# Additions of the query rope moved from VectorE to GpSimd in a two-layer decoder step

## Chip, cores and metric

The kernel runs on one core of one Trainium2 chip. The metric is device time in microseconds (us) of one execution; given are the median of several runs and the time of one further execution that was profiled.

## The reference

One inference step of a two-layer decoder trunk in float32: 512 prompt tokens and 8 x 8 sample tokens (576 in all), model width 1024. Layer 0 is multi-head latent attention with a convolutional feed-forward block, layer 1 a gated linear recurrence with another. What matters here are the queries of layer 0, 16 heads with 64 plain and 32 rotary channels:

```python
def apply_rope(x, cos, sin):
    half = x.shape[-1] // 2
    x1 = x[..., :half].astype(jnp.float32)
    x2 = x[..., half:].astype(jnp.float32)
    return jnp.concatenate([x1 * cos - x2 * sin, x1 * sin + x2 * cos], axis=-1).astype(x.dtype)

q = (cq @ w_uq).reshape(b, t, N_HEADS, QK_NOPE + QK_ROPE)
q_nope = rmsnorm(q[..., :QK_NOPE], g_qn)
q_rope = apply_rope(rmsnorm(q[..., QK_NOPE:], g_qr), cos[:, None], sin[:, None])
```

Afterwards keys and values are made from the latent rows (w_uk, w_uv), the prompt attends to itself, the samples to 2048 cached tokens each, and the feed-forward and recurrent layers follow. They are the larger part of the time and are not touched.

## The kernel before

Activations lie transposed: channels on the 128 partitions, the 576 tokens along the free axis. Each product is made in three passes of float32 parts: high weights times high and low activations (lines 200 and 201), low weights times high activations (line 203). Weights come as tiles of 128x1024. For each tile t SyncE issues the load, ScalarE makes the high half (`split_hi`, line 171), GpSimd the low half (`split_lo`, line 194, one subtraction with both inputs in SBUF), and TensorE uses both. There are four tile slots. GpSimd's order of work is written out by hand in its block (lines 2351 to 2377).

The query projection (`uq_pe`, `uq_act`, `uq_dve`) has twelve slices p = 0 to 11, two in a tile: tiles 7 to 11 (UQ0 = 7) for p = 0 to 9 and tile 14 for p = 10 and 11. The two key tiles UK0, UK1 (12, 13) are split by `uk_low` (lines 648, 649), the two value tiles UV0, UV1 (15, 16) by `split_lo`, and the output tiles begin with WO0 = 17. Slices 1, 4, 6 and 9 hold rope channels of four heads each (`ROPES`); the other eight hold plain channels.

For each slice TensorE makes the product, VectorE copies it out of PSUM (`uq_evacuate`, line 757), ScalarE squares it (line 729), TensorE sums the squares (`uq_sum`, line 232 through a helper), ScalarE makes the inverse root (lines 290, 292), and VectorE scales. A plain slice needs two scalings of 64 partitions (line 766). A rope slice is scaled at line 772, TensorE rotates it (`uq_rotate`, line 232 again), VectorE multiplies by the cosine (`uq_cos`, line 781) into `qt[0]` and the rotated one by the sine (`uq_sin`, line 786) into `qt[1]`, and `uq_place` (line 793) adds the two in four additions of 32x576, one for each head. `qt[0]` and `qt[1]` are shared by the four rope slices, so `uq_cos` of the next one waits (line 780) for the additions of the last. `uq_sum` of slice p, where slice p - 2 is a rope slice, waits for that slice's sine product (line 680), because the two use the same PSUM banks:

```python
if p - 2 in ROPES:
    pe.wait_ge(u_ch, 3 * ROPES.index(p - 2) + 2)
```

VectorE's order in slice p is: copy of p, additions of p - 3 if that is one of the first three rope slices, cosine of p - 2, scaling of p - 1, sine of p - 2. The additions of the last rope slice are already on GpSimd, behind the low half of tile 16.

The value products (`value_block`, lines 847 to 849) wait for the low halves of both value tiles (line 832). TensorE then works on, without long idle times, through the attention of the prompt.

Of the kernel before, what the change touches and what calls it, by code (L numbers as in the profile page):

```python
# [45 lines left out]
DOWN0, UQ0, UK0, UV0, WO0 = 0, 7, 12, 15, 17  # L46
UQ_TILE = [UQ0 + p // 2 if p < 10 else UK0 + 2 for p in range(12)]
# [30 lines left out]
def build(nc, I, O):  # L78
    with ExitStack() as ctx:
# [3 lines left out]
        def sem(name):  # L83
            return ctx.enter_context(nc.semaphore(name))
# [36 lines left out]
        def f32(v):  # L121
            return v.bitcast(F32)
# [29 lines left out]
        w_hi, w_lo, w_lh, w_used = sem("w_hi"), sem("w_lo"), sem("w_lh"), sem("w_used")  # L152
# [38 lines left out]
        def split_lo(pool, t, it=0):  # L191

            pool.wait_ge(w_hi, t + 1 + 4 * it)
            pool.tensor_tensor(wlo[:, t % RING, :], raw[:, t % RING, :], f32(whi[:, t % RING, :]),  # L194
                               ALU.subtract).then_inc(w_lo, 1)
# [80 lines left out]
        def norm_add(pool, i, c):  # L276
            if c == 0:
                return
            pool.wait_ge(n_sq, DC * (i - 1) + c + 1)
            if c >= 2:  # L280
                pool.wait_ge(n_ac, (DC - 1) * (i - 1) + c - 1)
            pool.tensor_tensor(rs[1], rs[1], sq[c % 2], ALU.add).then_inc(n_ac, 1)
# [180 lines left out]
        def down_add(pool, c):  # L463

            pool.wait_ge(d_sq, c + 1)
            if c in (2, 3):
                pool.wait_ge(d_ac, c - 1)
            acc_ = rs[1] if c < 4 else rs[2]
            pool.tensor_tensor(acc_, acc_, d_square[c], ALU.add).then_inc(d_ac, 1)
# [70 lines left out]
        def down_low(dve, c):  # L540
            dve.wait_ge(d_hi, c + 1)
            hi, lo = (cq_hi[:, c, :], cq_lo[:, c, :]) if c < 4 else (ckv_hi[:, c - 4, :], ckv_lo[:, c - 4, :])
            dve.tensor_tensor(lo, down_dst(c), f32(hi), ALU.subtract).then_inc(d_lo, 1)
# [31 lines left out]
        def rope_key(dve):  # L575
            dve.wait_ge(d_rs, 3)
            dve.scalar_tensor_tensor(out=krw[0:DR, 1, :], in0=krw[0:DR, 0, :], scalar=smallg[0:DR, G_KR:G_KR + 1],
                                     in1=krw[0:DR, 3, :], op0=ALU.mult, op1=ALU.mult).then_inc(kr_n, 1)
            dve.wait_ge(kr_n, 1)
            dve.wait_ge(s_cst, 16)  # L580
            dve.tensor_tensor(krw[0:DR, 2, :], krw[0:DR, 1, :], cosT[0:DR, :], ALU.mult).then_inc(kr_c, 1)

        def rope_key_turned(dve):
            dve.wait_ge(kr_rot, 1)
            dve.tensor_tensor(two(krw[0:DR, 3, :]), pair(3)[0:DR], two(sinT[0:DR, :]), ALU.mult).then_inc(kr_c, 1)
            dve.wait_ge(kr_c, 2)
            dve.tensor_tensor(krw_rope[:, :], krw[0:DR, 2, :], krw[0:DR, 3, :], ALU.add).then_inc(kr_ok, 1)
# [7 lines left out]
        def down_store(sp):  # L595
# [15 lines left out]
        u_ln, u_rs, u_n, u_rot, u_ch, u_f = (sem("u_ln"), sem("u_rs"), sem("u_n"), sem("u_rot"), sem("u_ch"),  # L611
                                             sem("u_f"))
# [3 lines left out]
        ROPES = [p for p in range(12) if UQ_CHUNK[p] >= 8]  # L616
# [28 lines left out]
        def uk_low(pool, k):  # L645
            t = UK0 + k
            pool.wait_ge(w_hi, t + 1)
            pool.tensor_tensor(uk[:, 1, k, 0:768], raw[:, t % RING, 0:768], f32(uk[:, 0, k, 0:768]), ALU.subtract)
            pool.tensor_tensor(uk[:, 1, k, 896:1152], raw[:, t % RING, 768:1024], f32(uk[:, 0, k, 896:1152]),
                               ALU.subtract).then_inc(w_lo, 1)  # L650
# [97 lines left out]
        def uq_evacuate(dve, p):  # L748
            a = UQ_ACC[p]
            if p % 2:  # L750
                dve.wait_ge(w_used, UQ_TILE[p] + 1)
            else:
                dve.wait_ge(u_half, p // 2 + 1)
            if p >= 2:
                dve.wait_ge(u_sq, p - 1)
                uq_done(dve, p - 2)
            dve.tensor_copy(two(qraw[:, p % 2, :]), pair(a % 2)).then_inc(acc_free[a % 2], 1)

        def uq_finish(dve, p):
            c, a = UQ_CHUNK[p], UQ_ACC[p]  # L760
            dve.wait_ge(u_rs, p + 1)
            dve.wait_ge(acc_free[a % 2], a // 2 + 1)
            if c < 8:
                for k in range(2):
                    r = slice(DN * k, DN * k + DN)
                    ins = dve.scalar_tensor_tensor(out=qc[0:DN, 2 * c + k, :], in0=qraw[r, p % 2, :],
                                                   scalar=smallg[r, G_QNS:G_QNS + 1], in1=rs[p % 2][r, :],
                                                   op0=ALU.mult, op1=ALU.mult)
                ins.then_inc(u_f, 1)
                return  # L770
            r = ROPES.index(p)
            dve.scalar_tensor_tensor(out=qrn[:, r % 2, :], in0=qraw[:, p % 2, :],
                                     scalar=smallg[:, G_QRS:G_QRS + 1], in1=rs[p % 2],
                                     op0=ALU.mult, op1=ALU.mult).then_inc(u_n, 1)

        def uq_cos(dve, q):
            r = ROPES.index(q)
            dve.wait_ge(u_n, r + 1)
            if r:
                dve.wait_ge(u_ch, 3 * r)  # L780
            dve.tensor_tensor(qt[0], qrn[:, r % 2, :], cosT, ALU.mult).then_inc(u_ch, 1)

        def uq_sin(dve, q):
            r = ROPES.index(q)
            dve.wait_ge(u_rot, r + 1)
            dve.tensor_tensor(two(qt[1]), pair(2 + q % 2), two(sinT), ALU.mult).then_inc(u_ch, 1)

        def uq_place(eng, q):
            r = ROPES.index(q)
            eng.wait_ge(u_ch, 3 * r + 2)  # L790
            for k in range(4):
                part = slice(DR * k, DR * k + DR)
                ins = eng.tensor_tensor(qc[DN:DN + DR, 4 * (UQ_CHUNK[q] - 8) + k, :], qt[0][part, :], qt[1][part, :], ALU.add)
            ins.then_inc(u_ch, 1)

        def uq_dve(dve):
            for p in range(12):
                uq_evacuate(dve, p)
                if p == 1:
                    rope_key_turned(dve)  # L800
                if p - 3 in ROPES[:-1]:
                    uq_place(dve, p - 3)
                if p == 0:
                    rope_key(dve)
                    down_low(dve, 4)
                    down_low(dve, 5)
                if p - 2 in ROPES:
                    uq_cos(dve, p - 2)
                if p:
                    uq_finish(dve, p - 1)  # L810
                if p - 2 in ROPES:
                    uq_sin(dve, p - 2)
            for odd in range(2):
                dve.memset(qs[DN * odd:DN * odd + DN, :, :].rearrange("p (h o) t -> p h o t", o=2)[:, :, 1 - odd, :], 0.0)
            uq_finish(dve, 11)
# [842 lines left out]
        def proj_pool(pool, t0, i):  # L1658
            for d in range(DC):
                split_lo(pool, t0 + d + LEAD)  # L1660
                norm_add(pool, i, d)
# [645 lines left out]
        def _(sp):  # L2307
# [39 lines left out]
            sp.wait_ge(s_x[0], 144)  # L2347
            sp.wait_ge(s_x[1], 32)

        @block.gpsimd  # L2350
        def _(pool):
            pool.wait_ge(w_hi, 1)
            for c in range(0, 1024, 256):
                pool.tensor_tensor(wlo[:, 0, c:c + 256], raw[:, 0, c:c + 256], f32(whi[:, 0, c:c + 256]), ALU.subtract)\
                    .then_inc(w_lh if c < 768 else w_lo, 1)
            for t in range(1, UK0):
                split_lo(pool, t)
                if t - LEAD in (1, 2, 3, 5):
                    down_add(pool, t - LEAD)
            for k in range(2):  # L2360
                uk_low(pool, k)
            for t in range(UQ_TILE[11], WO0):
                split_lo(pool, t)
            pool.wait_ge(w_lo, WO0)
            uq_place(pool, ROPES[-1])
            pool.wait_ge(u_ch, 3 * len(ROPES))
            sample_pool(pool)
            split_lo(pool, WO0 + 3)
            for d in range(DC):
                if d >= 4 - LEAD:  # L2370
                    split_lo(pool, WO0 + d + LEAD)
                norm_add(pool, 1, d)
            ffn_pool(pool, FFN0, 2)
            gw_pool(pool)
            rec_pool(pool)
            proj_pool(pool, OUT0, 3)
            ffn_pool(pool, FFN1, None)
# [118 lines left out]
```

## Time and profile before

| | us |
|---|---|
| median of 3 runs (lowest, highest) | 1963.13 (1960.33, 1964.82) |
| profiled execution, time | 1960.57 |
| its span in the profile | 1958.8 |
| TensorE busy in the span | 1925.7 |
| VectorE, ScalarE, GpSimd busy | 1072.2, 757.8, 702.8 |
| mean granted clock of TensorE | 0.997 |

The span is what the records of the engines cover; the execution's own time is 1.8 us longer. Times within the trace count from the span's start. The queries are made between about 70 and 137 us. A granted clock of 1.00 is 2.4 GHz, one near 0.5 is 1.2 GHz.

### The profile page before, as it was taken

Reading aid. Unit: us, or ns where it says so; the run is one execution under the profiler, and the core shown is the slowest. Engines: PE = TensorE matmul, PEld = TensorE weight load, DVE = VectorE, ACT = ScalarE, POOL = GpSimd, SP = SyncE. Lnnn points to the kernel's source line nnn. Section 1 sums busy time; section 2 is a strip of 40 time slices with the busy share of each in tenths; the row PEclk is TensorE's granted clock in tenths of the full one; section 3 lists DMA queues with packets and bytes.
Section 4 is the critical chain, followed back from the end, with each engine's and each line's share of the span. In section 5 each row is a group of like instructions: output and inputs, shape, how many; then the busy total and the mean of one; then the engine's idle time right before and its main releaser. Section 6 shows DMA issues by size and latency. Waiting matters only on the chain.

```text
span 1958.8 us, 36321 instructions
## 1 busy us (share of the span) xinstructions
PE 1925.7 (98%) x13285; PEld 1847.6 (94%) x13285; DVE 1072.2 (55%) x1844; ACT 757.8 (39%) x1508; POOL 702.8 (36%) x690
## 2 busy tenths in 40 slices
PE   7999999999999999999999999999999999999999
PEld 7886669999999999999999999999999999999998
DVE  3677755565556555468525425428864852542541
ACT  4555555554555555332112112247653211221221
POOL 3340003432223223343433333366544343333331
PEclk9999999999999999999999999999999999999999
DMA  5321101111111110222222222332222232222222
GB/s 148 65 65 36 25 13 43 38 31 47 37 38 34 44 38 14 80 76 86 82 80 86 86 77 85 86 98 76 75 64 86 76 85 86 77 84 86 82 79 91
DMA packets 253078, 131.47 MB, mean 67 GB/s; under 512 B 43073, under 2 KB 250754, under 8 KB 252882
## 3 DMA queue, kind: packets, MB, share of 16 engines
q1 hardware_dynamic: 252802, 129.61, 23.8%
q8 instruction: 77, 1.26, 0.3%
q14 instruction: 43, 0.35, 0.1%
q10 hardware_dynamic: 156, 0.25, 0.0%
HBM read 126.21 MB, written 3.61 MB: 66 GB/s over the span
## 4 chain that ended last, share of the span: by engine, by line
PE 87%; DVE 8%; ACT 2%; issue 2%; DMA 0%; DVEq 0%; ACTq 0%; POOL 0%; POOLq 0%
PE ps L200 18%; PE ps L203 18%; PE ps L201 18%; PE ps L1220 7%; PE ps L1218 7%; PE ps L1219 7%; PE ps L1248 3%; PE ps L1023 2%; PE ps L998 2%; PE ps L1185 2%; DVE arena L1856 1%; PE ps L232 1%; PE ps L1014 1%; DVE arena L2112 1%; DVE arena L1830 1%
## 5 line engine op out<-in xcount | busy, mean ns | idle before, releaser
L200 PE MATMUL ps<-split,whi 128*128 128x288 f32 x3024 | 889.1, 296 | 8.7 <-DVE split L273 3.4
L201 PE MATMUL ps<-split,whi 128*128 128x288 f32 x3024 | 885.2, 295 | 0.0
L203 PE MATMUL ps<-split,wlo 128*128 128x288 f32 x3024 | 856.2, 295 | 0.0
L194 POOL TENSOR_TENSOR wlo<-raw,whi 128x1024 fp32r<-128x1024 f32 x187 | 456.4, 2442 | 613.7 <-ACT whi L171 613.4
L200 PEld LDWEIGHTS ps<-split,whi 128*128 128x128 f32 x3024 | 569.1, 188 | 12.5 <-issue 11.2
L201 PEld LDWEIGHTS ps<-split,whi 128*128 128x128 f32 x3024 | 569.0, 188 | 0.4
L203 PEld LDWEIGHTS ps<-split,wlo 128*128 128x128 f32 x3024 | 556.2, 188 | 0.0
L171 ACT CAST whi<-raw 128x1024 fp32r<-128x1024 f32 x187 | 194.7, 1042 | 375.2 <-DMA raw<-in_ffn_w_up 228.4
L1218 PE MATMUL ps<-split,split 128*128 128x384 f32 x768 | 268.2, 349 | 0.0
L1468 DVE TENSOR_REDUCE ssq<-arena 128x16 f32<-128x1024 f32 x128 | 156.1, 1220 | 186.6 <-ACT arena L1330 186.6
L1220 PE MATMUL ps<-split,split 128*128 128x384 f32 x768 | 257.8, 336 | 0.0
L1219 PE MATMUL ps<-split,split 128*128 128x384 f32 x768 | 257.1, 335 | 0.0
L1330 ACT ACTIVATE arena<-ps 128x384 f32<-128x384 f32 (+1 forms) x384 | 174.6, 456 | 184.6 <-PE ps L1220 181.5
L1375 POOL CAST krT<-split 32x128 fp32r<-32x128 f32 x128 | 36.6, 286 | 456.4 <-DVE split L1363 307.7
L305 DVE TENSOR_TENSOR xT<-xT,ps 128x576 f32 (+1 forms) x56 | 42.2, 754 | 261.7 <-PE ps L203 261.7
L1219 PEld LDWEIGHTS ps<-split,split 128*128 128x128 f32 x768 | 144.7, 188 | 0.0
L1218 PEld LDWEIGHTS ps<-split,split 128*128 128x128 f32 x768 | 144.4, 188 | 0.1
L1220 PEld LDWEIGHTS ps<-split,split 128*128 128x128 f32 x768 | 144.1, 188 | 0.0
L1774 ACT ACTIVATE arena<-arena 128x592 f32<-128x592 f32 x48 | 33.6, 700 | 278.9 <-DVE arena L1844 278.9
L1856 DVE TENSOR_TENSOR arena<-arena,work 128x576 f32<-128x576 f32 x48 | 93.7, 1951 | 1.6
L1697 DVE TENSOR_TENSOR arena<-ps,work 128x288 f32<-128x288 f32 x56 | 25.6, 458 | 96.3 <-PE ps L203 93.4
L1363 DVE TENSOR_TENSOR split<-ps,split 128x256 fp32r<-128x256 f32 (+1 forms) x128 | 57.6, 450 | 26.2 <-ACT split L1275 26.2
(282 smaller groups left out, 2097.1 us busy)
## 6 DMA issues: line engine op xcount, KB each, us to landing
raw<-in_ffn_w_up SPq DMA_DIRECT2D x96, 512.0 KB, 3.8
raw<-in_ffn_w_down SPq DMA_DIRECT2D x48, 512.0 KB, 3.8
arena<-in_cache_ckv SPq DMA_DIRECT2D x128, 128.0 KB, 2.0
raw<-in_rec_w_in SPq DMA_DIRECT2D x16, 512.0 KB, 3.9
raw<-in_attn_w_o SPq DMA_DIRECT2D x8, 512.0 KB, 4.2
raw<-in_rec_w_out SPq DMA_DIRECT2D x8, 512.0 KB, 4.1
raw<-in_attn_w_down SPq DMA_DIRECT2D x7, 512.0 KB, 7.8
raw<-in_attn_w_uq SPq DMA_DIRECT2D x48, 64.0 KB, 2.1
```

The source lines that it names most:

```text
L171: act.copy(whi[:, t % RING, :], raw[:, t % RING, :]).then_inc(w_hi, 1)
L194: pool.tensor_tensor(wlo[:, t % RING, :], raw[:, t % RING, :], f32(whi[:, t % RING, :]), ALU.subtract).then_inc(w_lo, 1)
L200: pe.matmul(o, wh, a, start=first, stop=False)
L201: pe.matmul(o, wh, b, start=False, stop=False)
L203: mm = pe.matmul(o, wl, a, start=False, stop=last)
L1218: pe.matmul(ps[:, j, 0:384], ct(ct_hi, i)[:, k, :], uk[:, 0, k, col], start=(k == 0), stop=False)
L1219: pe.matmul(ps[:, j, 0:384], ct(ct_hi, i)[:, k, :], uk[:, 1, k, col], start=False, stop=False)
L1220: mm = pe.matmul(ps[:, j, 0:384], ct(ct_lo, i)[:, k, :], uk[:, 0, k, col], start=False, stop=(k == 1))
L1248: mm = pe.matmul(ps[:, 7, 0:KL + 1], s_all[par][0:n, k, :], rhs, start=(k == 0), stop=(k == SEQ_BLOCKS - 1))
L1330: act.activation(dst, src, ACT.Square).then_inc(kb_sq, 1)
L1468: dve.tensor_reduce(ssq[:, (i // 4) % 2, (i % 4) * NH:(i % 4 + 1) * NH], sqk[:, i % 2, :].rearrange("p (h e) -> p h e", e=DN), AX.X, ALU.add)\
L1856: ch(dve.tensor_tensor(hf[:, j, :], hf[:, j, :], rs[0], ALU.mult))
```

## The change

The additions of the first three rope slices leave VectorE's queue. GpSimd's queue gets a function `place` that waits for its own last low half, makes the four additions, and waits for the last of them. It is called behind the low half of tile 10 (slice 1), between the two key tiles (slice 4), behind the low half of tile 14 (slice 6), and, for slice 9, where the additions stood before. Nothing else is changed.

```diff
@@ uq_dve
                 uq_evacuate(dve, p)
                 if p == 1:
                     rope_key_turned(dve)
-                if p - 3 in ROPES[:-1]:
-                    uq_place(dve, p - 3)
                 if p == 0:
@@
+        def place(pool, r, t):
+
+            pool.wait_ge(w_lo, t + 1)
+            uq_place(pool, ROPES[r])
+            pool.wait_ge(u_ch, 3 * r + 3)
+
         @block.gpsimd
         def _(pool):
...
             for t in range(1, UK0):
                 split_lo(pool, t)
+                if t == UQ0 + 3:
+                    place(pool, 0, t)
                 if t - LEAD in (1, 2, 3, 5):
                     down_add(pool, t - LEAD)
-            for k in range(2):
-                uk_low(pool, k)
-            for t in range(UQ_TILE[11], WO0):
+            uk_low(pool, 0)
+            place(pool, 1, UK0)
+            uk_low(pool, 1)
+            split_lo(pool, UQ_TILE[11])
+            place(pool, 2, UQ_TILE[11])
+            for t in range(UV0, WO0):
                 split_lo(pool, t)
-            pool.wait_ge(w_lo, WO0)
-            uq_place(pool, ROPES[-1])
-            pool.wait_ge(u_ch, 3 * len(ROPES))
+            place(pool, 3, WO0 - 1)
             sample_pool(pool)
```

## Rows read from the trace of the kernel before

**Rows 1.** The page, part 1: busy us, share of the span, instructions.
```profile
PE 1925.7 (98%) x13285; PEld 1847.6 (94%) x13285; DVE 1072.2 (55%) x1844; ACT 757.8 (39%) x1508; POOL 702.8 (36%) x690
```

**Rows 2.** The chain in order of time, 66 to 160: start, us, what.
```profile
94.54 0.75 DVE arena L793
...
98.44 2.85 DVE arena L766
...
111.69 1.26 DVE arena L793
...
115.28 2.26 DVE arena L772
```

**Rows 3.** Line 793, all its instructions: min/median/max ns, first and last start.
```profile
L793 DVE TENSOR_TENSOR arena<-work,arena x12: 749/750/1259, 94.5 to 125.2; 32x576 f32<-32x576 f32 x12
L793 POOL TENSOR_TENSOR arena<-work,arena x4: 1398/1632/1848, 137.1 to 141.9; 32x576 f32<-32x576 f32 x4
```

**Rows 4.** Timeline of GpSimd: start, us, instruction, [idle before, releaser].
```profile
98.12 2.54 POOL L194 TENSOR_TENSOR wlo<-raw,whi 128x1024 fp32r<-128x1024 f32 x1 [7.31 <-ACT whi L171]
109.83 1.83 POOL L648 TENSOR_TENSOR split<-raw,split 128x768 fp32r<-128x768 f32 x1 [9.16 <-ACT split L643]
111.61 0.73 POOL L649 TENSOR_TENSOR split<-raw,split 128x256 fp32r<-128x256 f32 x1
...
120.16 2.73 POOL L194 TENSOR_TENSOR wlo<-raw,whi 128x1024 fp32r<-128x1024 f32 x1 [2.04 <-ACT whi L171]
126.92 5.28 POOL L194 TENSOR_TENSOR wlo<-raw,whi 128x1024 fp32r<-128x1024 f32 x2 [4.04 <-ACT whi L171]
137.10 6.68 POOL L793 TENSOR_TENSOR arena<-work,arena 32x576 f32<-32x576 f32 x4 [4.90 <-DVE arena L786]
```

**Rows 5.** Timeline of VectorE, same columns.
```profile
97.61 3.66 DVE L766 SCALAR_TENSOR_TENSOR arena<-arena,smallg,work 64x576 f32<-64x576 f32 x2
...
118.33 0.75 DVE L781 TENSOR_TENSOR work<-arena,cst 128x576 f32<-128x576 f32 x1
119.00 1.64 DVE L766 SCALAR_TENSOR_TENSOR arena<-arena,smallg,work 64x576 f32<-64x576 f32 x2
120.67 0.76 DVE L786 TENSOR_TENSOR arena<-ps,cst 128x576 f32<-128x576 f32 x1
...
139.75 0.84 DVE L766 SCALAR_TENSOR_TENSOR arena<-arena,smallg,work 64x576 f32<-64x576 f32 x1 [1.63 <-ACT work L292]
140.61 1.88 DVE L766 SCALAR_TENSOR_TENSOR arena<-arena,smallg,work 64x576 f32<-64x576 f32 x1
```

**Rows 6.** Timeline of TensorE, same columns.
```profile
102.31 0.37 PE L200 MATMUL ps<-split,whi 128*128 128x288 f32 x1 [1.02 <-DVE arena L757]
...
111.58 0.51 PE L200 MATMUL ps<-split,whi 128*128 128x288 f32 x1
...
117.58 1.24 PE L232 MATMUL ps<-arena,cst 128*128 128x288 f32 x4 [1.49 <-DVE arena L772]
...
121.88 1.13 PE L232 MATMUL ps<-work,cst 128*128 128x288 f32 x4
...
123.64 0.38 PE L200 MATMUL ps<-split,whi 128*128 128x288 f32 x1
...
133.74 0.61 PE L847 MATMUL ps<-whi,split 128*128 128x512 f32 x1
...
137.10 1.21 PE L232 MATMUL ps<-work,cst 128*128 128x288 f32 x4 [0.22 <-DVE arena L786]
```

**Rows 7.** Timeline of ScalarE, same columns.
```profile
112.68 0.69 ACT L292 ACTIVATE work<-work 128x576 f32<-128x576 f32 x1
...
128.30 1.05 ACT L171 CAST whi<-raw 128x1024 fp32r<-128x1024 f32 x1 [1.46 <-DMA raw<-in_attn_w_uv]
```

**Rows 8.** Windows: busy us (PE, PEld, DVE, ACT, POOL), granted clock, DMA share, GB/s.
```profile
17.00:20.50 3.50, 0.16 (x2) 0.00 (x0) 3.21 (x6) 1.81 (x3) 2.28 (x4) 1.00 1.14 301
20.50:24.00 3.50, 3.42 (x15) 3.45 (x16) 3.07 (x5) 3.50 (x6) 0.85 (x1) 0.52 0.29 30
```

## The prediction

> **What bounds the kernel now.** The page's first part says TensorE is busy 98% of the span [rows 1], so anything that does not move a TensorE instruction changes nothing. I then read the chain of waits between 93 and 122 us, because the moved instructions run there. The reader is to see that two of the three groups of four additions on VectorE (line 793) stand on the chain [rows 2]: from 94.54 and from 111.69. What each delays is the next entry: line 766 at 98.44, and line 772 at 115.28. The third group, from 122.87, is not on the chain: TensorE has work throughout it. The timeline of TensorE gives the price of the two [rows 6]: it idles 1.02 us before 102.31 (slice 6, waiting for the accumulator of slice 5) and 1.49 us before 117.58 (rotation of rope slice 6, waiting for line 772). Together 2.51 us: the most that relief of VectorE can return, since all else in this stretch is TensorE's own work.
>
> **What is moved.** Three groups of four additions leave VectorE and enter GpSimd's queue; the fourth group is on GpSimd before and after, behind the same instruction, so it costs nothing. No DMA and no matmul is added. What one group costs: on VectorE 4 x 0.75 = 3.0 us, on GpSimd at least 4 x 1.40 = 5.6 us [rows 3]. The group that GpSimd runs already took 6.68 us with two VectorE instructions in it [rows 4, 5], so I charge (6.68 - 5.6) / 2 = 0.54 us per VectorE instruction with both inputs in SBUF that falls into it. The other direction: a VectorE instruction of this kind issued while GpSimd works stands until that instruction is over. Line 766 is 0.81 us alone, and the pair from 97.61 took 3.66 us beside GpSimd's low half from 98.12 [rows 4, 5]. Copies and products out of PSUM (lines 757, 786) are not held: line 786 took 0.76 us.
>
> One row is weighed against a rule. The second row of line 766 [rows 5], at 139.75, took 0.84 us although one of GpSimd's additions was in flight. The Trainium skill (SBUF — State Buffer, the rules on port contention) says the shared pair is an exclusive lock for the whole instruction, so each collision would cost the later engine all that is left of the other's. By it a collision costs GpSimd 0.82 and not 0.54 us, and the sum below would be some 1 us more. I keep the measured 0.54.
>
> **Part one, the gain.** Group 0 now starts when line 786 of rope slice 1 is over, at about 93.9, and has two collisions: 6.7 us, over at 100.6. The low half of tile 11, before at 98.12, starts 2.5 us later; its reader, slice 8, starts at 111.58 - 1.02 [rows 6], more than 7 us away: no cost. VectorE comes to line 766 at 94.54, loses about 1.5 us between the additions, and is done by 98.4 where it was done at 101.3. The copy that slice 6 waits for can follow slice 5 at once: **-1.02 us**. With everything 1.02 us earlier, the low part of the key tile UK0 runs on GpSimd from 108.8 to 111.4 (109.83 before, 1.83 + 0.73 us [rows 4]). Group 1 follows: 111.5 + 5.6 + 0.54 = 117.65. Line 772 waits for ScalarE's root, over at 112.68 + 0.69 - 1.02 = 112.35 [rows 7], stands behind one addition and is over by 113.6, before TensorE wants it at 115: **-1.49 us**. At the end of slice 9's product TensorE is 2.51 us ahead: 119.37 instead of 121.88.
>
> **Part two, what is late next.** VectorE's cosine product of rope slice 6 (line 781) overwrites what group 1 reads, and line 780 makes it wait for that group. Before, the group was on VectorE's own queue and over by 115.2; now it is over at 117.65, and all that is queued behind the wait on VectorE stands: the cosine product, the two scalings of slice 7 (line 766), the sine product (line 786). The last is waited for by TensorE's sum of slice 8, line 680, as both use one PSUM bank. In the same instant GpSimd starts its low part of UK1. If VectorE gets in first: cosine 117.7 to 118.45 (0.75 us [rows 5]); GpSimd's 1.83 us to 120.3; scaling to 121.1; GpSimd's 0.73 + 0.54 to 121.6; second scaling to 122.4; sine to 123.2. The sum starts at 123.3, against 121.88 [rows 6]: TensorE has gone from 2.5 us ahead to **1.4 us behind**, after a gap of 3.9 us. The low half of tile 14 goes from 121.65 to 124.55 (2.37 + 0.54), and slice 10 needs it at 123.64 + 1.4 = 125.05 [rows 6]: just hidden. Its cover is 0.5 us.
>
> **Part three, GpSimd's queue.** Group 2 is put ahead of the low halves of UV0 and UV1. Before, they ran from 126.92 for 5.28 us, over at 132.2 [rows 4], 1.5 us before the value products (line 847 at 133.74) which need both. Now: group 2 from 124.6, with the two scalings of slice 8 in it, 6.68 us to 131.3; the two halves again 5.28 us (one collision, with line 772 as before) to 136.6. The high half of UV1 is no limit: its load was in at 128.30 [rows 7], now 1.4 us later, and the copy takes about 1 us. Value products start at 136.7: **2.95 us late**, where TensorE's own work would have brought them at 135.2. The idle 0.22 us before 137.10 [rows 6], a wait for the sine product of slice 9, is swallowed: that product is over at about 139.7, just before the sum of slice 11 at 139.85. Behind it TensorE has little idle time to give (33 us in the whole span [rows 1]) and no later step waits for anything but work of this stretch's successors, so the shift goes to the end.
>
> **Sum:** -2.51 + 3.9 (gap before the sum of slice 8) + 1.5 (second gap before the value products) - 0.2 = **+2.7 us**. The profiled execution took 1960.57 us (span 1958.8, 1.8 us around it): it would be 1963.3. The median of three runs is 1963.13, 2.56 above; so 1965.8 for the median, +0.14%. Below 0.2% (3.9 us) a measurement of this kernel does not tell a difference from none.
>
> **Bounds.** What no row shows is which engine goes first when both wait for the same last addition, and how the collisions fall. Best: no gap is opened and all 2.5 us are kept, 1960.6. Worst: GpSimd first (rival 1 has its order) and each of the three collisions of part two and three costing it the whole 0.82 us of a line 766 instead of 0.54, some +4.5 us, 1967.6; with the clock of rival 1, +6.2, 1969.3.
>
> **Rival 1, slower: TensorE's gap drops its clock.** The forecast opens a gap of 3.9 us before the sum of slice 8. If GpSimd's UK1 instruction gets in before the cosine product, the second scaling falls behind the whole 2.37 us half of tile 14: 119.5, 120.3, 120.85, 121.65, 123.8, 124.55, 125.3, so the sum at 125.4, a gap of 6 us and +3.5 us in all. In the one place where TensorE stood nearly empty for 3.5 us the granted clock of the next 3.5 us was 0.52, the 1.2 GHz level [rows 8]: 3.5 x 0.48 = 1.7 us. So +4.4 (VectorE first) or +5.2 us (GpSimd first), 1967.5 to 1968.3. It decides from the moment the clock falls in either order. For it: the gap is longer than that one. Against: TensorE was busy before this gap, while the one in the rows came after sparse work. The Trainium skill (TensorE: Matmul & The Clock Gate, on avoiding throughput drops mid-kernel) says that idle gaps between bursts of matmuls return it to the low clock; the trace agrees in its one case. Chance 0.30.
>
> **Rival 2, the gain is kept.** If group 1 were over by 116.1, cosine, two scalings and sine (0.75 + 1.64 + 0.76) would be done when TensorE wants the sum at 119.37. That needs 4.6 us for the four additions, against the 5.6 of four undisturbed ones [rows 3], and group 2 would have to be out of the way of UV0 and UV1 as well. Then -2.5 us, 1960.6, still within the bound. Against: the shortest duration of an addition on GpSimd, 1398 ns. Chance 0.10.
>
> **Rival 3, the two cancel.** The gap before the sum of slice 8 opens, but the value products are not held: if VectorE's scalings miss group 2 and the halves, GpSimd is done 1.6 us sooner and the total is between 0 and +1.2 us, 1963.1 to 1964.3. For it: small shifts move collisions. Against: the queue is back to back from 111.5 on. Chance 0.15.
>
> **How the numbers follow.** Forecast 0.45 (nearly all within 0.2%, one part in six over it through the spread of runs, which was 1960.33 to 1964.82), rival 1 0.30 (most of it over), rivals 2 and 3 together 0.25 (within, a sliver faster). Slower 0.35, same 0.60, faster 0.05. The range runs from rival 2's 1960.6 to 1969.3, the worst bound.
>
> **What would show it.** Right: line 793 only on GpSimd, twelve more of about 1.4 to 1.9 us; no idle time of TensorE before slice 6 and before the rotation of slice 6; a new wait of VectorE's line 781 for GpSimd's 793 of 2 to 3 us near 115; a TensorE gap of about 4 us before line 232 near 123, and a second of 1 to 2 us before line 847, released by GpSimd's line 194 and ending near 136.7. Wrong: no gap near 123 (then group 1 was faster than charged or something else freed the cosine), value products before 134, or a granted clock under 1 between 118 and 128, which is rival 1.

## The result, and the profile after

The changed kernel took 1967.45 us in the median of 11 runs (1964.07 to 1968.6), the kernel before 1962.26 us (1959.12 to 1964.82, 11 runs). The ratio is 1.0026, 95% interval 1.0019 to 1.0034: slower by 5.1 us (3.7 to 6.7). The profiled execution has a span of 1963.5 us against 1958.8, 4.7 us more.

Runs of one kernel spread over 4.5 us (changed) and 5.7 us (before), so besides the ratios I use a distance inside the trace, from TensorE's sum of slice 3 (line 232) to the first prompt score (line 998 before, 996 now). It spans all that the change touches and nothing else of size. Each distance comes from one profile; how well it repeats within one kernel was not measured, but the idle times that an edit left alone came out within 0.05 us in every trace that has them (1.02, 1.04 and 1.06; 1.44, 1.49 and 1.49). TensorE's timeline of the kernel before:

```profile
93.92 0.48 PE L232 MATMUL ps<-work,cst 128*128 128x288 f32 x1 [0.21 <-DVE arena L786]
...
153.27 0.39 PE L998 MATMUL ps<-arena 96*128 96x128 f32 x2
```

and of the changed one (start, us, instruction, idle before and releaser):

```profile
93.54 1.21 PE L232 MATMUL ps<-work,cst 128*128 128x288 f32 x4 [0.20 <-DVE arena L786]
...
124.71 2.26 PE L232 MATMUL ps<-work,cst 128*128 128x288 f32 x4 [5.92 <-DVE arena L786]
...
137.96 0.60 PE L845 MATMUL ps<-whi,split 128*128 128x512 f32 x1
...
141.39 1.21 PE L232 MATMUL ps<-work,cst 128*128 128x288 f32 x4 [0.31 <-DVE arena L786]
...
157.54 0.39 PE L996 MATMUL ps<-arena 96*128 96x128 f32 x2
```

The distance was 59.35 us and is 64.00: +4.65, practically the whole difference of the spans. The two waits of TensorE of [rows 6] (1.02 and 1.49 us) are gone. In their place stands one of 5.92 us, before the sum of slice 8. Where it comes from is in the timeline of VectorE:

```profile
111.96 1.06 DVE L772 SCALAR_TENSOR_TENSOR arena<-arena,smallg,work 128x576 f32<-128x576 f32 x1 [1.74 <-ACT work L292]
113.73 0.76 DVE L757 COPY arena<-ps 128x576 f32<-128x576 f32 x1 [0.71 <-PE ps L203]
117.34 2.42 DVE L781 TENSOR_TENSOR work<-arena,cst 128x576 f32<-128x576 f32 x1 [2.86 <-POOL arena L793]
119.69 4.08 DVE L766 SCALAR_TENSOR_TENSOR arena<-arena,smallg,work 64x576 f32<-64x576 f32 x2
123.81 0.76 DVE L786 TENSOR_TENSOR arena<-ps,cst 128x576 f32<-128x576 f32 x1
```

and of GpSimd:

```profile
93.54 6.64 POOL L793 TENSOR_TENSOR arena<-work,arena 32x576 f32<-32x576 f32 x4 [3.10 <-DVE arena L786]
...
110.97 6.27 POOL L793 TENSOR_TENSOR arena<-work,arena 32x576 f32<-32x576 f32 x4
117.32 1.83 POOL L648 TENSOR_TENSOR split<-raw,split 128x768 fp32r<-128x768 f32 x1
119.11 1.24 POOL L649 TENSOR_TENSOR split<-raw,split 128x256 fp32r<-128x256 f32 x1
120.31 2.85 POOL L194 TENSOR_TENSOR wlo<-raw,whi 128x1024 fp32r<-128x1024 f32 x1
124.71 6.24 POOL L793 TENSOR_TENSOR arena<-work,arena 32x576 f32<-32x576 f32 x4 [1.54 <-DVE arena L786]
131.02 5.14 POOL L194 TENSOR_TENSOR wlo<-raw,whi 128x1024 fp32r<-128x1024 f32 x2
```

Group 1 occupies GpSimd from 110.97 to 117.24. The cosine product (line 781) waits 2.86 us for it. Then both engines start 20 ns apart, GpSimd at 117.32 and VectorE at 117.34, and VectorE's 0.75 us take 2.42. Of the two scalings, 1.64 us in [rows 5], the second stands behind the low half from 120.31: 4.08 us together. This is the order of rival 1. The granted clock in the gap and behind it (busy us of PE, PEld, DVE, ACT and POOL, then clock, DMA share, GB/s):

```profile
122.50:124.70 2.20, 0.00 (x0) 0.02 (x1) 2.17 (x3) 0.00 (x0) 0.66 (x1) 0.50 0.00 0
124.70:127.90 3.20, 3.19 (x12) 2.52 (x12) 0.53 (x1) 0.86 (x2) 3.08 (x3) 0.56 0.02 5
127.90:132.00 4.10, 4.10 (x31) 3.94 (x30) 3.44 (x3) 2.99 (x5) 3.96 (x3) 1.00 0.42 128
```

The clock fell to 0.50, the 1.2 GHz level, at about 120.7, some 1.9 us after TensorE's last product, and was back at 1.00 at about 127.5. TensorE worked 2.8 us at the low level; the sum of slice 8 took 2.26 us where others take 1.13 to 1.21. The answer on line 793 shows what moved:

```profile
L793 POOL TENSOR_TENSOR arena<-work,arena x16: 1393/1424/1857, 93.5 to 146.2; 32x576 f32<-32x576 f32 x16
```

VectorE is busy for 2.7 us less (1069.5 against 1072.2), though 12 additions of 0.75 us or more left it; GpSimd is busy for 19.1 us more (721.9 against 702.8). Most of what VectorE was spared it now spends standing inside its other instructions.

### The profile page after: what moved, and what is told of

It reads as the page before. It is cut to its first block, busy times and chain, and to the rows that moved or that the text cites. A ratio compares the mean times of both kernels' runs of the same rounds, so it can differ in the third digit from the quotient of the medians.

```text
span 1963.5 us, 36327 instructions
## 1 busy us (share of the span) xinstructions
PE 1927.3 (98%) x13285; PEld 1849.5 (94%) x13285; DVE 1069.5 (54%) x1832; ACT 757.9 (39%) x1508; POOL 721.9 (37%) x702
## 4 chain that ended last, share of the span: by engine, by line
PE 86%; DVE 9%; ACT 2%; issue 2%; POOL 0%; DMA 0%; DVEq 0%; ACTq 0%; POOLq 0%
PE ps L200 18%; PE ps L203 17%; PE ps L201 17%; PE ps L1218 7%; PE ps L1216 7%; PE ps L1217 7%; PE ps L1246 3%; PE ps L1021 2%; PE ps L996 2%; PE ps L1183 2%; DVE arena L1854 1%; PE ps L232 1%; PE ps L1012 1%; DVE arena L2110 1%; DVE split L1857 1%
```

## Experiments

Each was timed against the kernel before, in 11 runs (5 for group 1 alone, 9 for both scalings first, 7 for group 1 ahead of the key tiles). "Distance" is the one above (before 59.35, changed 64.00), with its difference from the kernel before in brackets; the start of the value products is counted from the same point (39.8 and 44.4). Groups 0, 1 and 2 are the additions of rope slices 1, 4 and 6. Where the clock fell, I also give the time that TensorE worked at the low level, read from windows of 0.2 us; half of it is my estimate of what the clock cost, good to some 0.3 us. (From the sum of slice 8 to the value products TensorE needs 11.86 us before and 13.25 us in the changed kernel, 1.39 more, with 2.8 us of work at the low level and no wait.)

**Group 0 alone.** In GpSimd's queue the calls for groups 1 and 2 are removed, and on VectorE:

```diff
+                if p - 3 in ROPES[1:-1]:
+                    uq_place(dve, p - 3)
```

> Only the additions of rope slice 1 are on GpSimd; those of slices 4 and 6 are back on VectorE, slice 9 as ever. Theory A (the loss comes from the wait of the cosine product of slice 6 for group 1, and the gap it opens in TensorE): that wait is gone, the idle 1.0 us before slice 6 is gone as in the changed kernel, the 1.5 us before the rotation of slice 6 are back; 1.0 us faster than before, value products 38.8 us behind the sum of slice 3 (39.8 before, 44.4 in the changed kernel). Theory B (each group costs some 1.6 us wherever it stands, through collisions at the SBUF ports, a third of the 4.7 us each): 1.6 us slower than before, value products at 41.4.

Distance 58.22 (-1.13), value products at 38.7: theory A to 0.1 us. The ratio, 1.0002 (0.9993 to 1.0011), does not tell a gain of that size from none. Theory B, which wanted value products at 41.4, is out. TensorE's remaining wait:

```profile
116.28 1.24 PE L232 MATMUL ps<-arena,cst 128*128 128x288 f32 x4 [1.49 <-DVE arena L772]
```

**Group 1 alone.** The calls for groups 0 and 2 are removed, `if p - 3 in ROPES[0:3:2]` on VectorE.

> Only the additions of rope slice 4 are on GpSimd. Theory A: this group alone carries the loss. Without group 0's gain its additions start 1.0 us later, near 112.5; TensorE still gains 1.5 us at the rotation of slice 6 and then stands about 6 us before the sum of slice 8, its clock falls to near 0.5; with group 2 off GpSimd's queue the value products follow TensorE's own work. Value products at 44 to 45.5 us behind the sum of slice 3, 4 to 5.5 us slower than before. Theory B: 1.6 us slower, value products at 41.4, no gap over 3 us.

Distance 66.12 (+6.8), value products at 46.5, ratio 1.0039 (1.0025 to 1.0053): the whole loss and more, the value products 1 us past the range expected. The gap is the same:

```profile
126.97 2.26 PE L232 MATMUL ps<-work,cst 128*128 128x288 f32 x4 [5.88 <-DVE arena L786]
```

So the change's loss is group 1's; group 0 only paid some of it back. The stretch behind the gap:

```profile
127.00:130.20 3.20, 3.20 (x10) 2.52 (x11) 3.13 (x5) 0.90 (x2) 0.00 (x0) 0.50 0.02 5
```

Here the clock stayed low until about 132.1: TensorE worked 5.1 us at the low level, against 2.8 us in the changed kernel. That is 1.1 us more, and with the 1.1 us of group 0 that are not gained here it makes up the 2.1 us between the two distances.

**Group 2 alone.** The calls for groups 0 and 1 are removed, `if p - 3 in ROPES[0:2]` on VectorE.

> Only the additions of rope slice 6 are on GpSimd. Theory A, with the queue of part three of the prediction: group 2 from 123.0 to 129.6, the low halves of the two value tiles 5.3 us behind it, value products at 134.9 instead of 133.7: 41 us behind the sum of slice 3, 0.9 us slower than before, TensorE idle about 1.1 us in front of them and its clock at 1.00. Theory C (the queue of GpSimd does not reach the value products): no change, 39.8. Theory B: 41.4.

Distance 60.49 (+1.1), value products at 41.3, ratio 1.0007 (0.9998 to 1.0016). The queue of part three is there, with the size forecast; TensorE's and GpSimd's rows:

```profile
134.24 0.50 PE L847 MATMUL ps<-whi,split 128*128 128x512 f32 x1 [0.97 <-POOL wlo L194]
```
```profile
122.00 6.88 POOL L793 TENSOR_TENSOR arena<-work,arena 32x576 f32<-32x576 f32 x4
128.96 5.23 POOL L194 TENSOR_TENSOR wlo<-raw,whi 128x1024 fp32r<-128x1024 f32 x2
```

In the changed kernel this wait is hidden, since the gap before the sum of slice 8 makes TensorE later than GpSimd (its low halves are over at 136.2, and TensorE begins the value products at 137.96).

**Cosine product first.** GpSimd's low part of UK1 waits for the cosine product of slice 6, which forces the order of the forecast.

```diff
             place(pool, 1, UK0)
+            pool.wait_ge(u_ch, 7)
             uk_low(pool, 1)
```

> The changed kernel with one wait more: GpSimd begins the low part of UK1 only when the cosine product of slice 6 is over. Theory A: the order that the forecast took. Cosine 117.4 to 118.2, scalings 0.8 and 1.3 us of waits between GpSimd's instructions instead of a whole 2.4 us half; gap of TensorE before the sum of slice 8 about 4 us instead of 5.9; value products near 42.5 to 43.5 behind the sum of slice 3, held by the low half of the second value tile; 2.7 to 3.5 us slower than before, so 1.2 to 2 us faster than the changed kernel. Theory B (order at the ports does not matter): as the changed kernel, within 0.4 us.

One wait more, and the distance is 62.70 instead of 64.00, value products at 43.1; ratio 1.0015 (1.0006 to 1.0024). The gap:

```profile
122.10 2.26 PE L232 MATMUL ps<-work,cst 128*128 128x288 f32 x4 [3.19 <-DVE arena L786]
```

The order in which the two engines get in is worth 2.7 us of gap and 1.3 us of time. The rest went to the clock:

```profile
122.00:126.00 4.00, 3.90 (x13) 3.25 (x14) 0.82 (x2) 1.57 (x3) 3.86 (x3) 0.50 0.03 10
```

It fell some 2.2 us into the gap of 3.19 us and was back only at about 127.8, so that TensorE worked 5.7 us at the low level, against 2.8 us in the changed kernel: 1.4 us more lost, which is what the shorter gap did not give back. The value products did not wait (GpSimd's low halves were over at 136.1, TensorE came at 136.7).

**Both scalings first.** As before, but the wait is `pool.wait_ge(u_f, 5)`.

> The changed kernel with GpSimd's low part of UK1 waiting until both scalings of slice 7 are over. Theory A: nothing of VectorE is held between group 1 and the sine product: cosine from 117.4, scalings to 119.8, sine to 120.6, so the gap of TensorE before the sum of slice 8 is about 2 us, too short for the clock to fall; but GpSimd loses 1.2 to 2.4 us more, and the low half of tile 14 and those of the value tiles become the bound: value products near 43 us behind the sum of slice 3, 3 to 3.5 us slower than before, with most of TensorE's idle time now in front of slice 10 and of the value products. Rival (only the gap at slice 8 matters): 0 to 1 us slower than before.

Distance 62.33 (+3.0), value products at 43.1, ratio 1.0022 (1.0012 to 1.0032). The gap before slice 8 shrinks to 1.78 us and the next one appears, as theory A has it:

```profile
119.71 1.21 PE L232 MATMUL ps<-work,cst 128*128 128x288 f32 x4 [1.78 <-DVE arena L786]
...
123.76 0.40 PE L200 MATMUL ps<-split,whi 128*128 128x288 f32 x1 [1.97 <-POOL wlo L194]
```

The clock forecast missed: two short gaps close together also dropped it, 0.62 in the four microseconds from 124.0; TensorE worked 3.4 us at the low level, so some 1.7 of the +3.0 us are the clock.

**The clock alone.** TensorE gets 48 transposes of a key tile, whose result nothing reads, in front of the sum of slice 8.

```diff
+                    if p == 9:
+                        pe.wait_ge(w_loaded[UK0 % RING], loaded(UK0))
+                        pe.wait_ge(acc_free[1], 9)
+                        for j in range(6 * DC):
+                            pe.transpose(ps[:, 2 + j % 8 // 4, (j % 4) * P:(j % 4 + 1) * P],
+                                         raw[:, UK0 % RING, (j % 8) * P:(j % 8 + 1) * P], ident)
                     uq_sum(pe, p - 1)
```

> The changed kernel with 48 extra transposes of the key tile UK0 on TensorE ahead of the sum of slice 8, about 5.2 us of work in a gap of 5.9, into a PSUM bank that is written afresh behind them. The wait stays, only the clock is held up. Theory: granted clock stays 1.00 behind the gap, the sum of slice 8 and the transposes behind it take 1.2 + 0.9 us instead of 2.3 + 1.2, value products 1.2 to 1.6 us earlier than in the changed kernel (43 instead of 44.4 behind the sum of slice 3). Rival (the clock costs nothing, since GpSimd's queue bounds the value products anyway, near 137): less than 0.5 us.

Distance 62.59, 1.41 us less than the changed kernel, value products at 43.2 (1.2 less); ratio 1.0018 (1.0009 to 1.0027). The work fills the gap, and the sum takes its 1.21 us again:

```profile
119.33 5.40 PE L700 MATMUL ps<-cst,raw 128*128 128x128 f32 x48
125.43 1.21 PE L232 MATMUL ps<-work,cst 128*128 128x288 f32 x4 [0.69 <-DVE arena L792]
```
```profile
125.40:128.60 3.20, 3.17 (x22) 2.94 (x23) 1.07 (x2) 1.90 (x4) 3.06 (x3) 1.00 0.11 10
```

So of +4.65 us some 1.4 are the clock; 3.2 are what the wait costs beyond the 2.5 us gained.

**Group 1 ahead of both key tiles.** `place(pool, 1, UK0 - 1)` ahead of `uk_low(pool, 0)`, group 2 on VectorE.

> Groups 0 and 1 on GpSimd, but group 1 ahead of both key tiles' low parts, and group 2 back on VectorE. Theory A: group 1 starts when the sine product of slice 4 is over, near 109.3, and ends near 115.4, two us earlier than in the changed kernel; the cosine product waits until then, no gap above 2 us before the sum of slice 8, clock 1.00; the low half of tile 14 ends near 123 and holds slice 10 by about 2 us. Value products at 39 to 40.5 us behind the sum of slice 3: within 1 us of before. Theory B: two groups, 3.1 us slower.

Distance 62.09 (+2.7), value products at 42.5, ratio 1.0028 (1.0017 to 1.0040): the expectation missed by 2 us. Group 1 did end at 115.4, but the cosine product then met the key tile's low part again (2.44 us), the scalings took 3.56, and the gap was 3.66 us. The clock fell as well (0.50 from 122.8 to 126.0, 3.4 us of work at the low level, some 1.7 us lost), where 1.00 was expected. I had moved the end of the group and forgotten what starts at that end.

**Group 1 on VectorE, one step later.** Calls for groups 1 and 2 removed; group 2 is on VectorE in its old place, and the additions of slice 4 come behind the scaling of slice 6.

```diff
                 if p:
                     uq_finish(dve, p - 1)
+                if p - 3 == ROPES[1]:
+                    uq_place(dve, p - 3)
```

> Group 0 on GpSimd; groups 1 and 2 on VectorE, but group 1 one step later, behind the scaling of slice 6. Theory: TensorE's rotation of slice 6 no longer waits, since that scaling goes first, and the additions fill time in which VectorE has nothing on the chain. Both gains of 1.0 and 1.5 us stand with no wait added: 2 to 2.5 us faster than before, value products at 37.3 to 37.8 us behind the sum of slice 3. Rival (the copy of slice 8, now behind the additions, is late by as much): 1 us faster, as with group 0 alone.

Distance 61.40 (+2.05), ratio 1.0017 (1.0008 to 1.0026): a miss with the wrong sign. The additions took 5.02 us beside UK1's low part and pushed the copy of slice 8 to 117.92, so the sine product was over at 121.8 and TensorE waited 3.06 us. Most of the loss is then the clock:

```profile
122.40:125.80 3.40, 3.40 (x15) 2.87 (x14) 3.33 (x5) 1.94 (x4) 0.83 (x1) 0.50 0.03 5
```

These 3.4 us of work at the low level cost some 1.6 of the 2.05 us; TensorE's idle times are only 0.6 us longer than before. The wait of 1.49 us had hidden that VectorE's queue, not one instruction of it, is nearly as long as TensorE's: in [rows 5, 6] the sine product ends at 121.43 and the sum that needs it starts at 121.88, 0.45 us apart.

**The wait taken away by buffers.** Order as in the changed kernel; the products of slices 4 and 6 get buffers in a part of SBUF that is used only later, and the additions a semaphore of their own.

```diff
-        qt = [rs[2], area(A_OT + 3744, T)]
+        qt_a = [rs[2], area(A_OT + 3744, T)]
+        qts = [qt_a, [area(A_V + 1024, T), area(A_V + 2048, T)],
+               [area(A_V + 3200, T), area(A_V + 2624, T)], qt_a]
...
-            if r:
-                dve.wait_ge(u_ch, 3 * r)
+            if r == 3:
+                dve.wait_ge(u_pl, 2)
```

> The changed kernel, same order of work, but the additions of slices 4 and 6 read cosine and sine products from buffers of their own, so the cosine product of slice 6 no longer waits for group 1. That is the wait alone, taken away. Theory A: the cosine product follows the copy of slice 8 near 114.5 us, the sum of slice 8 has no gap over 1 us and the clock stays at 1.00; what is left is GpSimd's queue: slice 10 waits 1 to 2 us for the low half of tile 14, which ends near 123, and the value products for theirs, near 135: 41 to 42 us behind the sum of slice 3 (39.8 before, 44.4 in the changed kernel), 1.2 to 2.2 us slower than before. Rival (the queue follows TensorE once the wait is gone): value products at 37.5, 2.3 us faster than before.

Distance 62.83 (+3.5), ratio 1.0016 (1.0007 to 1.0025). The second half of theory A holds (value products wait 2.03 us for GpSimd), the first only in part: the gap before the sum of slice 8 went from 5.92 to 2.70 us, not under 1. VectorE shows why:

```profile
114.28 1.96 DVE L784 TENSOR_TENSOR arena<-arena,cst 128x576 f32<-128x576 f32 x1
116.17 4.27 DVE L769 SCALAR_TENSOR_TENSOR arena<-arena,smallg,work 64x576 f32<-64x576 f32 x2
```

No semaphore holds these (781 and 766 in the other kernels); they start early and stand inside, 1.2 us in the cosine product and 2.6 in the scalings, behind what GpSimd has in flight. A little over half of the gap (3.22 of 5.92 us) was the wait, the rest collisions. The clock stayed at 1.00 behind this gap, but fell behind the later wait of 2.03 us (0.51 from 137.3 to 140.8), which is some 1.6 of the +3.5 us.

**Groups late in GpSimd's queue.** The same buffers; `place` of group 1 behind the low half of tile 14, of group 2 behind those of both value tiles.

> The same buffers, and the groups later in GpSimd's queue: slice 4 behind the low half of tile 14, slice 6 behind those of both value tiles. No low half stands behind a group that it did not stand behind before, except the value tiles behind slice 4's group, 120.2 to 126.4, which ends as their high halves become ready. Theory A: both waits of TensorE (1.0 and 1.5 us) are gone and no new one comes: value products at 37.3 to 38.2 us behind the sum of slice 3, 1.6 to 2.5 us faster than before (0.08 to 0.13%). Rival B (collisions at the ports cost time wherever the groups stand): 39.8 or more, no gain.

Distance 60.90 (+1.55), ratio 1.0013 (1.0004 to 1.0022). Up to the value products the best but one (39.0, before 39.8), then a new gap:

```profile
133.00 0.50 PE L848 MATMUL ps<-whi,split 128*128 128x512 f32 x1 [0.98 <-POOL wlo L194]
```
```profile
138.28 0.97 PE L232 MATMUL ps<-work,cst 128*128 128x288 f32 x3 [2.26 <-DVE arena L789]
```

This is slice 9's sine product, behind scalings of 3.86 us that stand in the group 2 moved there. The clock stayed at 1.00 throughout. Rival B is right for the total: in each place tried, some scaling or product of VectorE stood with these groups.

**The groups on VectorE, later.** The same buffers, group 0 on GpSimd, and

```diff
+                if p in (9, 10):
+                    uq_place(dve, ROPES[p - 8])
```

> Group 0 on GpSimd as in the changed kernel; groups 1 and 2 on VectorE with the buffers of their own, moved in time instead of to another engine: slice 4's additions behind the copy of slice 9, slice 6's behind that of slice 10, where VectorE had 2 to 3 us of idle time in the run with late groups. Theory (both gains of 1.0 and 1.5 us are to be had if no wait and no collision replaces the additions): rotation of slice 6 without a wait, no gap over 0.5 us of TensorE up to the value products, which start 37.3 to 38 us behind the sum of slice 3 (39.8 before); prompt scores 57 to 57.6 us behind it (59.35 before); 1.8 to 2.4 us faster than before, 0.09 to 0.12%. Rival (VectorE's queue is full in any order): scores at 58.2, as with group 0 alone, or later.

Distance 59.71 (+0.4), ratio 1.0008 (0.9999 to 1.0017). The 1.8 to 2.4 us that were expected did not come. TensorE has no wait over 0.25 us up to 121.5, but behind it waits for the scaling of slice 9, which stands behind additions that took 6.35 us beside the value tiles' low halves, 1.6 us each instead of 0.75:

```profile
135.55 0.75 PE L232 MATMUL ps<-arena,cst 128*128 128x288 f32 x2 [2.77 <-DVE arena L775]
```

**All groups on VectorE, later.** With group 0 behind the copy of slice 5: `if p in (5, 9, 10)`.

> The same, with group 0 on VectorE too, behind the copy of slice 5. Nothing runs on GpSimd that did not before. Theory: the wait of 1.0 us before slice 6 goes as well, since the copy of slice 5 now stands ahead of the additions; scores 57 to 57.6 us behind the sum of slice 3, within 0.3 us of the run with group 0 on GpSimd, which says that the gain is in the order of VectorE's queue and not in the engine. Rival (group 0 needs GpSimd): the wait before slice 6 stays or the scaling of slice 4 comes late at its rotation, scores at 58 or more.

Distance 61.16 (+1.8), ratio 1.0010 (1.0001 to 1.0019), the same gap in front of the rotation of slice 9 (2.70 us). The wait before slice 6 is gone, so that gain is in the order of VectorE's queue. Up to the value products this run is level with the last one (40.39 and 40.42). The 1.45 us between their distances come behind them, where the clock fell in this run and not in the other:

```profile
129.00:133.40 4.40, 1.70 (x8) 1.04 (x7) 4.21 (x6) 1.60 (x3) 0.22 (x1) 1.00 0.41 120
133.40:136.80 3.40, 3.40 (x10) 2.66 (x9) 3.16 (x6) 1.01 (x2) 0.55 (x1) 0.50 0.00 0
```

The total is a miss for both reasons: the gap at slice 9 and the clock. No version tried beats the kernel before; the nearest is group 0 alone, whose 1.1 us show in the trace and not in the times.

## Why the prediction was right, and what it got too small

The median landed inside the range, on the forecast's side, but 5.1 us above the kernel before, not 2.7. The likeliest case did not happen; rival 1 did, which had 0.30. By the prediction's own line of 0.2% the measured 0.26% is a slowdown, an outcome that it had at 0.35, and its own sign of being wrong showed (a clock under 1 between 118 and 128). The time lies in the range because rival 1 and a worst case on top of it had been worked out; the forecast's own sum was too small by some 2 us.

In the prediction's terms the sum came out as -2.51 + 5.92 (gap before the sum of slice 8, for 3.9) + 0 (gap before the value products, for 1.5) + 0.1 (for -0.2) + 1.4 (clock, for 0) = +4.9, against the 4.65 of the distance.

- What bounds the kernel, and the price of the relief: right. TensorE's waits of 1.02 and 1.49 us went, and TensorE was early at slice 9 by about the 2.5 us forecast. Group 0 alone gave 1.13 us for the 1.02. One reading inside it was off: the scalings behind group 0 began at 96.18 and not at 94.54, because they wait for ScalarE's root until then. They were over at 98.91 (98.4 said), which cost nothing.
- The cost of a group: right. 6.64 us for group 0 (6.7 said), 6.27 from 110.97 for group 1 (6.14 from 111.5).
- "If VectorE gets in first": the step that failed. The forecast took that order for the likeliest with no row behind it. GpSimd was 20 ns ahead (20 to 30 ns also in the runs with group 1 alone, with the clock held up, and with group 1 ahead of the key tiles: all four traces that have this meeting), and the sum of slice 8 came at 124.71; with the 0.38 us by which this trace was ahead already at the sum of slice 3 it is 125.1, against the 125.4 worked out in rival 1. The gap was 5.92 us instead of 3.9. The wait that forces the other order gave back 1.3 us.
- The clock, the second step that failed: the forecast had it at 1.00, rival 1 at 1.7 us; it measured 1.4. With the cosine product first it fell in a gap of 3.19 us, and with group 1 ahead of the key tiles behind one of 3.66 us, both after dense work, so the forecast's own gap of 3.9 us would most likely have dropped it, and my "against" (TensorE was busy before) was no argument. Even with VectorE first, as forecast, the distance was +3.35 us.
- Part three: right as a mechanism (0.97 us of waiting with group 2 alone, its distance +1.1 where 0.9 was expected), but not additive to the first gap. In the changed kernel GpSimd was done at 136.16 (136.6 said) and TensorE came later.
- The price of a collision: VectorE's cosine product, issued 20 ns behind GpSimd's 1.83 us, was over at 119.76, where GpSimd's 117.32 + 1.83 and its own 0.75 would give 119.90. The rule of the exclusive pair (the Trainium skill, SBUF — State Buffer, the section on its two separate sides) says that the engine that starts first holds the shared pair for its whole instruction and the other fully blocks. I had weighed it lighter than one row of 0.84 us; the trace agrees with it nearly here, but not to the end of the recorded time in every row, so I leave the exact moment of release open.
- Rivals 2 and 3 fell: no run with group 1 on GpSimd kept the gain or came out even, and the run that took only the wait away still had 2.70 us of gap.

What stays open: the 11 runs of the changed kernel lie in two bunches (four from 1964.07 to 1965.53, seven from 1967.42 to 1968.6). The profiled one, 1965.27, is of the lower. Whether the upper bunch has another order at some meeting of the two engines or a longer low clock was not tried; the latter would be of that kind, as 2.8 us of work at the low level in one trace and 5.1 to 5.7 us in two others show. The ratios of the experiments lie from 0.4 us below to 1.5 us above what the distance gives, that of group 1 ahead of the key tiles 2.8 us above; one profile each cannot say why. Why one gap of about 2.7 us dropped the clock and another did not is open as well.

## What to carry to other kernels

Before moving work off a crowded engine, write down its whole queue up to the next instruction that TensorE needs, once with the work gone and once with the wait that takes its place; relief of 1.5 us at one instruction is worth little if the queue behind is 0.45 us from being the bound. GpSimd and VectorE are no two free engines when both read two inputs from SBUF: work moved between them comes back as longer instructions, and a meeting decided by 20 ns can be worth more than a microsecond. A gap on TensorE costs its length and often the clock too, here 1.4 to some 2.8 us more; two orders of work that differ by a few tenths of a microsecond in idle time can differ by 1.5 us through the clock alone.

## What was not expected of the hardware

- The length of a gap did not decide whether the clock fell. It fell in a gap of 3.19 us behind dense matmuls, behind gaps of 1.78 and 1.97 us with 2 us of work between, and behind single gaps of 2.03 us (buffers) and 2.70 us (all groups on VectorE). It stayed at 1.00 behind gaps of 2.26 us (groups late), 2.70 us (buffers) and 2.77 us (groups on VectorE, later).
- Four additions on VectorE, 3.04 us alone, took 3.19 to 6.35 us beside GpSimd's low halves; the same additions on GpSimd, 5.6 us alone, took 5.8 to 7.05 us. At worst the slower engine lost 1.5 us over the four and the faster one 3.3 us.
